# Low half of a split weight written over its raw tile, in a weight ring of four slots

### Which function is being tuned?

```python
def swiglu(x, w_gate, w_up, w_down):
    return (jax.nn.silu(x @ w_gate) * (x @ w_up)) @ w_down

def hybrid_layer(x, pos, ...):
    x = x + 0.5 * swiglu(rmsnorm(x, ffn1_norm), ffn1_w_gate, ffn1_w_up, ffn1_w_down)
    h = rmsnorm(x, mix_norm) @ w_in
    ...
    x = x + jnp.concatenate([o_a, o_b, o_c], axis=-1) @ w_out
    x = x + 0.5 * swiglu(rmsnorm(x, ffn2_norm), ffn2_w_gate, ffn2_w_up, ffn2_w_down)
    return x

def _rg_lru_branch(x, gate, conv_w, conv_b, w_a, b_a, w_x, b_x, lam):
    xc = _causal_dwconv(x, conv_w, conv_b).astype(jnp.float32)
    xg = xc.reshape(b, s, LRU_BLOCKS, LRU_BW)
    r = jax.nn.sigmoid(jnp.einsum('bsnd,nde->bsne', xg, w_a).reshape(b, s, w) + b_a)
    i = jax.nn.sigmoid(jnp.einsum('bsnd,nde->bsne', xg, w_x).reshape(b, s, w) + b_x)
    log_a = -LRU_C * r * jax.nn.softplus(-lam)
    a = jnp.exp(log_a)
    u = jnp.sqrt(-jnp.expm1(2.0 * log_a)) * (i * xc)
    ...
    _, hs = lax.associative_scan(combine, (a, u), axis=1)
    return hs * jax.nn.gelu(gate.astype(jnp.float32))
```

### What was edited?

`w_lo` gets the place of `w_raw`: the subtraction writes its result over the raw tile that it reads. A load therefore waits for `w_used`, the matmuls of the unit that held the slot, and ScalarE waits for the load alone. `AHEAD` goes from three to two. The four units that hold fewer than 1024 elements per partition are split at their width. Units of fewer than 128 columns are loaded with 128 (the column offset of one item changes with it).

```diff
--- before.py
+++ after.py
@@ -33,7 +33,7 @@
 NEG = -1e30
 TAKEN = -3e38
 RING = 4
-AHEAD = RING - 1
+AHEAD = RING - 2
 
 
 AQ, AK, AV, BQ, BK, BV, IQ, IK, IW, CQ, CKV, CKR = (
@@ -106,9 +106,10 @@
     HH = sb("h_hi", [P, KT, S], F32R)
     HL = sb("h_lo", [P, KT, S], F32R)
 
+    RAW_AT = place["at"]
     RAW = sb("w_raw", [P, RING, D])
     WH = sb("w_hi", [P, RING, D], F32R)
-    WL = sb("w_lo", [P, RING, D], F32R)
+    WL = sb("w_lo", [P, RING, D], F32R, RAW_AT)
     G0 = place["at"]
     place["at"] += 88 * KB
     GH = sb("g_hi", [P, FT, S], F32R, G0)
@@ -177,28 +178,29 @@
         return RAW[:, slot(c), 0:kt * width].rearrange("p (k c) -> p k c", k=kt)
 
     def load(sp, q, c, dst, src):
-        sp.wait_ge(w_lo, q * RING + (c + 1))
+        sp.wait_ge(w_used, q * RING + (c + 1))
         pass_wait(sp)
         sp.dma_start(dst, src).then_inc(raw_in[slot(c)], 16)
 
-    def load_cols(sp, q, c, w, c0, width=P):
-
-        dst = raw_tile(c, KT, P)
-        load(sp, q, c, dst if width == P else dst[:, :, 0:width],
-             w[:, bass.ds(c0, width)].rearrange("(k p) c -> p k c", p=P))
+    UNIT_WIDTH = {U_UQ: 864, U_UQ + 1: 576, U_UKV: 640, U_UKV + 1: 640}
+
+    def load_cols(sp, q, c, w, c0):
+
+        load(sp, q, c, raw_tile(c, KT, P), w[:, bass.ds(c0, P)].rearrange("(k p) c -> p k c", p=P))
 
     def hi(act, q, c):
         if isinstance(q, int) and q * RING + c >= UNITS:
             return
         act.wait_ge(raw_in[slot(c)], q * 16 + 16 * (c // RING + 1))
-        act.wait_ge(w_used, q * RING + (c + 1))
-        act.activation(WH[:, slot(c), :], RAW[:, slot(c), :], ACT.Copy).then_inc(w_hi, 1)
+        w = UNIT_WIDTH.get(c, D)
+        act.activation(WH[:, slot(c), 0:w], RAW[:, slot(c), 0:w], ACT.Copy).then_inc(w_hi, 1)
 
     def lo(dve, q, c):
         if isinstance(q, int) and q * RING + c >= UNITS:
             return
         dve.wait_ge(w_hi, q * RING + (c + 1))
-        dve.tensor_tensor(WL[:, slot(c), :], RAW[:, slot(c), :], WH[:, slot(c), :].bitcast(F32),
+        w = UNIT_WIDTH.get(c, D)
+        dve.tensor_tensor(WL[:, slot(c), 0:w], RAW[:, slot(c), 0:w], WH[:, slot(c), 0:w].bitcast(F32),
                           ALU.subtract).then_inc(w_lo, 1)
 
     def products(pe, bank, c, cols, xh, xl, start=True, stop=True):
@@ -511,7 +513,7 @@
         + [item(18 + t, "rope", QB[0:m, t, :], M=m, scale=0.125) for t, m in enumerate((128, 128, 64))]
         + [item(21 + t, "rope", KB_[0:m, t, :], M=m) for t, m in enumerate((128, 128, 64))]
         + [item(24 + t, "v", VB[:, :, t * P:t * P + m], M=m) for t, m in enumerate((128, 128, 64))]
-        + [item(27, "rope_in_place", KC[64:96, 0, :], M=96, rows=slice(64, 96), cos=2)])
+        + [item(27, "rope_in_place", KC[64:96, 0, :], M=96, col=32, rows=slice(64, 96), cos=2)])
     c_scale = 96 ** -0.5
     c_items = (
         [item(h // 3, "rope_in_place", QC[0:96, h, :], M=96, kt=3, col=(h % 3) * 96, stride=288 if h < 3 else 192,
@@ -695,8 +697,8 @@
                 second_unit(dve, q, c, items, s)
 
     def mix_sp(sp, q, w_in, w_uq, w_ukv, w_out):
-        load_cols(sp, q, U_MIX, w_in, IK, 32)
-        load_cols(sp, q, U_MIX + 1, w_in, IW, 8)
+        load_cols(sp, q, U_MIX, w_in, IK)
+        load_cols(sp, q, U_MIX + 1, w_in, IW)
         load_cols(sp, q, U_MIX + 2, w_in, IQ)
         load_cols(sp, q, U_MIX + 3, w_in, IQ + P)
         for t in range(9):
@@ -705,10 +707,10 @@
             load_cols(sp, q, U_MIX + 13 + t, w_in, c0)
         n = U_MIX + 18
         for c0 in (BQ, BK, BV):
-            for t, m in enumerate((128, 128, 64)):
-                load_cols(sp, q, n, w_in, c0 + t * P, m)
+            for t in range(3):
+                load_cols(sp, q, n, w_in, c0 + t * P)
                 n += 1
-        load_cols(sp, q, n, w_in, CKR - 64, 96)
+        load_cols(sp, q, n, w_in, CKR - 96)
         assert n + 1 == U_UQ
         for t, (h, m) in enumerate(((0, 3), (3, 2))):
             load(sp, q, U_UQ + t, raw_tile(U_UQ + t, 3, m * 96),
@@ -1646,7 +1648,7 @@
         for m in range(8):
             load_cols(sp, 0, C0 + U_MEMQ + m, A["w_in_2"], MEMQ + m * P)
         branch_sp(sp, C0 + U_BR["mem"], BRANCH["mem"])
-        load_cols(sp, 0, C0 + U_FOXF, A["w_in_2"], FOXF, 16)
+        load_cols(sp, 0, C0 + U_FOXF, A["w_in_2"], FOXF)
         for c, cols in ((FOX_C, (FOXQ, FOXK, FOXV)), (SB_C, (SBQ, SBK, SBV))):
             with sp.Fori(0, 2) as hb:
                 for a, c0 in enumerate(cols):
```

### What does the profiler show before the change?

How to read it: one execution, slowest core, us unless ns; L and a number is a source line. 1 busy time by engine, 2 the same in 40 slices (tenths; PEclk the granted TensorE clock), 3 DMA queues, 4 the chain that set the end, 5 groups by cost and what they waited for, 6 DMA issues and landing times.

```text
span 4433.4 us, 53069 instructions
## 1 busy us (share of the span) xinstructions
PE 4256.6 (96%) x18044; PEld 3223.6 (73%) x18044; DVE 1627.5 (37%) x2652; ACT 1427.3 (32%) x2346; POOL 255.2 (6%) x283
## 2 busy tenths in 40 slices
PE   7999989999999999899999899999999999889999
PEld 6887755688878887556888788846567667667887
DVE  3323564333233325653332343322222122544542
ACT  3222323332232223233322243322223553533331
POOL 1100000011001100000110000000000000000110
PEclk9999977899999999877999899958579999999999
DMA  3333210123323333100233231301013012222332
GB/s 115 99 96 88 70 40 20 34 81 99 98 75 98 95 91 78 50 22 15 81 95 99 71 110 53 87 1 48 10 48 85 23 35 72 64 82 76 95 99 81
DMA packets 494700, 308.11 MB, mean 69 GB/s; under 512 B 23856, under 2 KB 476080, under 8 KB 494288
## 3 DMA queue, kind: packets, MB, share of 16 engines
q1 hardware_dynamic: 490848, 296.70, 23.2%
q0 software_dynamic: 2544, 7.34, 0.6%
q10 hardware_dynamic: 1152, 2.10, 0.1%
HBM read 303.54 MB, written 2.16 MB: 69 GB/s over the span
## 4 chain that ended last, share of the span: by engine, by line
PE 76%; issue 16%; PEld 2%; DVE 2%; ACT 1%; POOL 1%; DVEq 1%; DMA 0%; PEldq 0%; ACTq 0%; POOLq 0%; SPq 0%
PE bank L209 19%; PE bank L210 19%; PE bank L211 19%; PE bank L841 6%; PE bank L860 4%; PE bank L848 2%; PE bank L251 2%; PE bank L1357 1%; PE bank L1351 1%; PEld bank L211 1%; PEld bank L209 1%; PE bank L1371 1%; PE bank L1360 1%; PEld bank L210 1%; PE bank L581 1%
## 5 line engine op out<-in xcount | busy, mean ns | idle before, releaser
L209 PE MATMUL bank<-h_hi,w_hi 128*128 128x512 f32 (+2 forms) x3240 | 1290.1, 398 | 47.5 <-DVE h_lo L269 15.7
L210 PE MATMUL bank<-h_hi,w_lo 128*128 128x512 f32 (+2 forms) x3240 | 1274.8, 393 | 0.0
L211 PE MATMUL bank<-h_lo,w_hi 128*128 128x512 f32 (+2 forms) x3240 | 1273.4, 393 | 0.0
L201 DVE TENSOR_TENSOR w_lo<-w_raw,w_hi 128x1024 fp32r<-128x1024 f32 x571 | 739.0, 1294 | 1260.9 <-ACT w_hi L195 1254.9
L195 ACT ACTIVATE w_hi<-w_raw 128x1024 fp32r<-128x1024 f32 x571 | 601.2, 1054 | 648.6 <-PE bank L211 646.7
L209 PEld LDWEIGHTS bank<-h_hi,w_hi 128*128 128x128 f32 (+2 forms) x3240 | 609.1, 188 | 215.0 <-issue 33.2
L211 PEld LDWEIGHTS bank<-h_lo,w_hi 128*128 128x128 f32 (+2 forms) x3240 | 609.0, 188 | 138.7 <-issue 2.4
L210 PEld LDWEIGHTS bank<-h_hi,w_lo 128*128 128x128 f32 (+2 forms) x3240 | 609.6, 188 | 133.8 <-issue 4.0
L209 PE MATMUL bank<-g_hi,w_hi 128*128 (+1 forms) x880 | 342.3, 389 | 0.0
L210 PE MATMUL bank<-g_hi,w_lo 128*128 (+1 forms) x880 | 342.3, 389 | 0.0
L211 PE MATMUL bank<-g_lo,w_hi 128*128 (+1 forms) x880 | 342.3, 389 | 0.0
(11 more groups left out here) (302 smaller groups left out, 4086.3 us busy)
## 6 DMA issues: line engine op xcount, KB each, us to landing
w_raw<-in_w_in SPq DMA_DIRECT2D x148, 512.0 KB, 3.8
w_raw<-in_ffn_w_gate SPq DMA_DIRECT2D x88, 512.0 KB, 3.8
w_raw<-in_ffn_w_up SPq DMA_DIRECT2D x88, 512.0 KB, 3.8
w_raw<-in_ffn_w_down SPq DMA_DIRECT2D x88, 512.0 KB, 3.4
w_raw<-in_w_up SPq DMA_DIRECT2D x44, 512.0 KB, 3.8
w_raw<-in_w_branch SPq DMA_DIRECT2D x32, 512.0 KB, 3.9
w_raw<-in_w_out SPq DMA_DIRECT2D x24, 512.0 KB, 3.8
w_raw<-in_w_down SPq DMA_DIRECT2D x22, 512.0 KB, 3.3
```

Of the source, the lines that this page charges most:

```text
L201: dve.tensor_tensor(WL[:, slot(c), :], RAW[:, slot(c), :], WH[:, slot(c), :].bitcast(F32), ALU.subtract).then_inc(w_lo, 1)
L209: pe.matmul(bank, wh, xh, start=start, stop=False)
L210: pe.matmul(bank, wl, xh, start=False, stop=False)
L211: return pe.matmul(bank, wh, xl, start=False, stop=stop)
```

### What were the times without the change?

| | |
|---|---|
| time, median of 3 runs | 4440.2 us (4429.78 to 4449.93) |
| profiled execution, span | 4433.4 us |
| TensorE matmul busy | 4256.6 us, 96% |
| TensorE weight load busy | 3223.6 us, 73% |
| VectorE busy | 1627.5 us, 37% |
| ScalarE busy | 1427.3 us, 32% |
| GpSimd busy | 255.2 us, 6% |
| read from HBM | 303.54 MB, 69 GB/s over the span |

### What was expected?

TensorE itself was taken to bound the kernel nearly everywhere; 4440.2 us plus 16.3 us in the recurrence and 1 us for slowing after longer idle, together taken as 17, gave 4457 us (0.4% slower), range 4441 to 4475 us.

### What happened to the run time?

The kernel needs nearly the same time, 0.43% more.

The changed kernel takes 4459.6 us (median of 20 runs, 4431.97 to 4467.44) against 4436.0 us (20 runs, 4414.02 to 4450.47) for the kernel before: ratio 1.0043, 95% interval 1.0026 to 1.0060. The profiled execution of the changed kernel has a span of 4463.3 us.

A forecast was written before the change was run, and what follows sets the result against it.

The forecast's parts named there:

- the ring stays deep enough, smaller and wider transfers count 0: Where TensorE bounds the kernel: loads issued three units (16 us) ahead suffice; smaller conversions and wider narrow loads change time by 0.
- one unit more behind the late split, 3 x 5.43 us: In the recurrence: third and fourth units both follow the late split, adding one unit in three rounds, 16.3 us.

### Why was the prediction right?

**The main cause.** Splits of weight units (ScalarE rounds a unit, VectorE writes the rest) two units ahead instead of three lengthen the gated recurrence of the second block, four rounds of four weight units: from its first Gelu to its last 116.6 us instead of 101.6, 15.0 us or 0.34% of the kernel, of a measured 0.43% (0.26 to 0.60%). With this one constant alone changed in the kernel before, the stretch took 116.5 us and the time was 0.34% up (0.08 to 0.61%); with the third split put back in the recurrence alone, in the changed kernel, the stretch took 98.3 us and the time was that of the kernel before (ratio 0.9990, 0.9963 to 1.0017).

**The step "the ring stays deep enough, smaller and wider transfers count 0"** held for the change as made. In a feed-forward stretch TensorE ran 443 matmuls in 100 us at the full clock, 442 before, and loads landed in the same 3.8 us. The narrow loads of 128 columns took the packets under 512 bytes from 23,856 to 10,544 and the bytes read from 303.54 to 307.61 MB, and neither shows in the time: with the new ring and these loads kept and the third split put back in the recurrence, the ratio to the kernel before was 0.9990. The Trainium skill, page "DMA: Bandwidth & Descriptors", section "Specifications", asks for at least 512 B for transfers at line rate; no run here put a price on that, as the loads were hidden either way. What the prediction did not see is that the ring is free only together with two splits ahead. With three, the new order made the kernel 0.80% slower (0.50 to 1.09%): a split then needs a load that has just been issued, and at the end of a feed-forward the split, VectorE's additions behind it and the norm's squares behind those came 4.2 us later, for which TensorE stood 2.3 us. Its waits on squares and one attention tile grew by 20.4 us, all of its idle time by 18.6 us, of the 33 us that the kernel lost; the rest stays open. The two parts of the change belong together, and the price of the pair is paid in the recurrence.

**The step "one unit more behind the late split, 3 x 5.43 us"** was the right mechanism in the right place: in each of the last three rounds one unit of matmuls more waits for the split that ScalarE makes only after its chain of gates and scan. That split served the fourth unit of a round and now serves the third; TensorE's wait for it went from 4.5 to 9.9 us each time, 13.5 to 29.7 us in all, and two units instead of one lie between it and the Gelu. From the end of the wait to the Gelu it took 8.0, 8.2 and 8.3 us before and 13.1, 12.6 and 13.8 us after; the time from a Gelu to the end of the next wait stayed at 25.6 to 25.8 us. Three rounds cost 5.1, 4.3 and 5.6 us, 15.0 in sum against 16.3 forecast. The first round was forecast at nothing and has a wait of 0.3 us.

**What stays open.** The measured ratio (0.43%, some 19 us) is 4 us above what the recurrence gives, and the 23.6 us between the medians are 8.6 us above it; the recurrence's 0.34% lies inside the interval of the ratio. The difference between the two profiled executions (29.9 us) is twice the recurrence's share, and 12.4 us of it lie in the two mixers (attention) of the first block, whose granted clock differs between executions: the same part of the program took 489.5 us at 0.82 in one profile and 468.1 us at 0.87 in another. Whoever reads the change off the two spans alone would find twice the effect.

### What carries over to other kernels?

When the prefetch depth of a ring goes down, look for the loop in which the producer is held up longest by other work of its own: one step less cost one unit of matmuls per round there, though ScalarE and VectorE are idle over 60% of the span. If buffers are to be saved, keep the depth in that loop alone; here one more split in the recurrence gave back the whole loss. And when a load starts later, splitting further ahead is no cure: the engine that splits then stands for the load, and its other work, which its program has behind the split, comes later (three splits ahead on the new order: 0.80% slower than the kernel before).

### What was new about the hardware?

After three idle gaps of 4.5 us in the recurrence TensorE's granted clock was 0.50 to 0.51 for the next 4.8, 5.3 and 5.3 us, after three of 9.9 us 0.50 for the next 4.0, 2.7 and 5.3 us, and from there 0.99 to 1.00. Matmuls of 512 columns started 0.43 us apart in the slow part and 0.227 us apart at full clock. The Trainium skill, page "TensorE: Matmul & The Clock Gate", section "Wait — 56ns, not 53.3ns?", gives 426.7 and 215.7 ns for these; the slow one agrees with the trace, the fast one is 11 ns longer here, and the measurement decides. In mixers with the same 1831 matmuls the granted clock was between 0.80 and 0.87 over five kernels, and the duration between 468 and 504 us (the longest with waits of TensorE added, in the kernel with three splits ahead on the new ring). The same program of this stretch took 468.1 us in one profile and 489.5 us in another, which sets the spread of a single profile above the effect that was looked for.
